# Three stages become one, the filter products go first, and two products wait block by block

## The diff under test

Five edits. The filter's inputs are loaded first, on two queues with semaphores of their own, and its products, sines and taps come ahead of or between the first modulation blocks; three spectra instead of one come before the third modulation block. The router's first products, and the mixer's first output products, wait for each block instead of all eight. In the router stage TensorE and ScalarE mark the end of the stage before the rest of the next stage's head. The last three stages are one: the first duo's scores, maxima and exponentials run inside the projections, and parts of the first two output tiles run inside the end of the attention, in other banks.

```diff
--- before.py
+++ after.py
@@ -497,6 +497,12 @@
         lb_ready, lb_e = sem("lb_ready"), sem("lb_e")
         K_BANKS = (0, 1, 2, 3, 6)
 
+        filt_2, fw3_in = sem("filt_2"), sem("fw3_in")
+
+        def loads_filter(sp):
+            sp.dma_start(zfeat[0:33, :], d["zfeat"]).then_inc(filt_in, 16)
+            sp.dma_start(fw1[0:33, :], d["hy_filt_w1"]).then_inc(filt_in, 16)
+
         def loads_sync(sp, c):
             if c == 0:
                 sp.dma_start(X[:, :, 0:T], d["x"]).then_inc(x_in, 16)
@@ -505,10 +511,10 @@
                 sp.dma_start(X[:, :, T:T2], d["ctx"]).then_inc(ctx_in, 16)
 
         def loads_act(act):
+            act.dma_start(fcol[0:64, :], d["fcol"]).then_inc(filt_2, 16)
+            act.dma_start(fw2[0:64, :], d["hy_filt_w2"]).then_inc(filt_2, 16)
             act.dma_start(cvec[:], d["cvec"]).then_inc(cvec_in, 16)
-            for dst, src in ((zfeat[0:33, :], d["zfeat"]), (fw1[0:33, :], d["hy_filt_w1"]), (fcol[0:64, :], d["fcol"]),
-                             (fw2[0:64, :], d["hy_filt_w2"]), (fw3[0:64, :], d["hy_filt_w3"])):
-                act.dma_start(dst, src).then_inc(filt_in, 16)
+            act.dma_start(fw3[0:64, :], d["hy_filt_w3"]).then_inc(fw3_in, 16)
             act.dma_start(vecs[:], d["vecs"]).then_inc(vecs_in, 16)
             act.dma_start(ident[:], d["ident"]).then_inc(vecs_in, 16)
             act.dma_start(decay, d["decay"]).then_inc(taps_in, 16)
@@ -559,39 +565,40 @@
                     mm.then_inc(k_mm, 1)
 
 
-            pe.wait_ge(filt_in, 16 * 5)
+            pe.wait_ge(filt_in, 16 * 2)
             nc.tensor.matmul(bank[6][0:64, 0:T], fw1[0:33, :], zfeat[0:33, :], start=True, stop=True).then_inc(f_mm, 1)
+            pe.wait_ge(f_sin, 1)
+            pe.wait_ge(filt_2, 32)
+            nc.tensor.matmul(bank[6][0:64, 0:T], fw2[0:64, :], fh[0:64, 0, :], start=True, stop=True).then_inc(f_mm, 1)
             pe.wait_ge(csil_ready, 3)
             mod_rows_pe(pe, 0)
-            mod_cols_pe(pe, 0)
-            pe.wait_ge(f_sin, 1)
-            nc.tensor.matmul(bank[6][0:64, 0:T], fw2[0:64, :], fh[0:64, 0, :], start=True, stop=True).then_inc(f_mm, 1)
             pe.wait_ge(f_sin, 2)
+            pe.wait_ge(fw3_in, 16)
             for t in range(TT):
                 for j in range(2):
                     nc.tensor.matmul(bank[2 * t + j][:], fh[0:64, 1, t * P:(t + 1) * P], fw3[0:64, j * HYW:(j + 1) * HYW],
                                      start=True, stop=True).then_inc(f_mm, 1)
+            mod_cols_pe(pe, 0)
             mod_rows_pe(pe, 1)
             mod_cols_pe(pe, 1)
             pe.wait_ge(taps_in, 32)
             pe.wait_ge(f_taps, 4)
-            spectra(0, 1)
+            spectra(0, 3)
             mod_rows_pe(pe, 2)
             mod_cols_pe(pe, 2)
             norm_sum_pe(pe, H, T2, range(DT))
-            spectra(1, 2)
+            mod_rows_pe(pe, 3)
             norm_spread_pe(pe, T2)
-            mod_rows_pe(pe, 3)
             mod_cols_pe(pe, 3)
-            spectra(2, 5)
+            spectra(3, 5)
 
         def mod_act(act, chain):
+            act.wait_ge(f_lin, 1)
+            nc.scalar.activation(fh[0:64, 0, :], farg[0:64, :], ACT.Sin).then_inc(f_sin, 1)
             act.wait_ge(cvec_in, 16)
             act.wait_ge(csil_ready, 1)
             for blk in range(2):
                 nc.scalar.activation(csil[:, blk, :, 0:2], cvec[:, :, 2 * blk:2 * blk + 2], ACT.Silu).then_inc(csil_ready, 1)
-            act.wait_ge(f_lin, 1)
-            nc.scalar.activation(fh[0:64, 0, :], farg[0:64, :], ACT.Sin).then_inc(f_sin, 1)
             act.wait_ge(f_lin, 2)
             nc.scalar.activation(fh[0:64, 1, :], farg[0:64, :], ACT.Sin).then_inc(f_sin, 1)
             act.wait_ge(x_ready, 1)
@@ -602,15 +609,15 @@
                 act.wait_ge(k_mm, m + 1)
                 nc.scalar.copy(hyk[:, m, :], bank[K_BANKS[m]][:])
 
-            spectrum(0)
+            for m in range(3):
+                spectrum(m)
             std_act(act, T2)
-            spectrum(1)
             for dst, src in SMALL:
                 act.dma_start(dst, src).then_inc(small_in, 16)
             act.wait_ge(lb_e, 1)
             nc.scalar.activation(lbt, lbt, ACT.Exp).then_inc(lb_ready, 1)
             modulate_act(act, mod1, 0, (0, 1))
-            for m in range(2, 5):
+            for m in range(3, 5):
                 spectrum(m)
 
         def mod_dve(dve, chain):
@@ -622,7 +629,7 @@
             C2 = 2 * float(np.pi) - C1
             MAGIC = 1.5 * 2.0 ** 23
             for l in range(2):
-                dve.wait_ge(filt_in, 16 * 5)
+                dve.wait_ge(filt_2, 32)
                 dve.wait_ge(f_mm, l + 1)
                 if l:
                     dve.wait_ge(f_sin, l)
@@ -634,21 +641,20 @@
                 chain.link(nc.vector.scalar_tensor_tensor(out=a, in0=n, scalar=-C1, in1=a, op0=ALU.mult, op1=ALU.add))
                 chain.link(nc.vector.scalar_tensor_tensor(out=a, in0=n, scalar=-C2, in1=a, op0=ALU.mult, op1=ALU.add))
                 nc.vector.tensor_scalar(a, a, -3.1415925, 3.1415925, ALU.max, ALU.min).then_inc(f_lin, 1)
-                if l == 0:
-                    mod_step_dve(dve, 0)
-            dve.wait_ge(x_in, 32)
-            nc.vector.tensor_tensor(X[:, :, 0:T], X[:, :, 0:T], pos, ALU.add).then_inc(x_ready, 1)
-            dve.wait_ge(x_ready, 1)
-            dve.wait_ge(vecs_in, 32)
-
-            lbv = vec("lb").rearrange("p (l n) -> p l n", l=2)
-            chain.link(nc.vector.tensor_tensor(lbc, lbv[:, 0, :], lbv[:, 1, :], ALU.max))
-            nc.vector.tensor_tensor(lbt, lbv, bc(lbc.unsqueeze(1), [P, 2, 8]), ALU.subtract).then_inc(lb_e, 1)
+            mod_step_dve(dve, 0)
             dve.wait_ge(taps_in, 32)
             for t in range(TT):
                 for j in range(2):
                     dve.wait_ge(f_mm, 3 + 2 * t + j)
                     nc.vector.tensor_tensor(hfilt[:, t, j, :], bank[2 * t + j][:], decay[:, t, :], ALU.mult).then_inc(f_taps, 1)
+            dve.wait_ge(x_in, 32)
+            nc.vector.tensor_tensor(X[:, :, 0:T], X[:, :, 0:T], pos, ALU.add).then_inc(x_ready, 1)
+            dve.wait_ge(x_ready, 1)
+            dve.wait_ge(vecs_in, 32)
+
+            lbv = vec("lb").rearrange("p (l n) -> p l n", l=2)
+            chain.link(nc.vector.tensor_tensor(lbc, lbv[:, 0, :], lbv[:, 1, :], ALU.max))
+            nc.vector.tensor_tensor(lbt, lbv, bc(lbc.unsqueeze(1), [P, 2, 8]), ALU.subtract).then_inc(lb_e, 1)
             mod_step_dve(dve, 1)
             mod_step_dve(dve, 2)
             norm_inv_dve(dve, T2)
@@ -677,6 +683,8 @@
 
         def tile_bank(i):
 
+            if i >= P13 + 20:
+                return bank[(i + 2) % NB]
             return bank[4 + i % 2] if N_C5 <= i < P13 else bank[i % NB]
 
         def tile_free(i):
@@ -1576,8 +1584,9 @@
         def out_mixed_pe(pe, m, r):
             b = out_bank[r]
             for j in range(2):
-                pe.wait_ge(ym_done, 8 * m.hf + 8)
                 for k in range(8):
+                    if r == 0 and j == 0:
+                        pe.wait_ge(ym_done, 8 * m.hf + k + 1)
                     mm = nc.tensor.matmul(b[:, j * T:(j + 1) * T], w_q(m, OUT[r], k, j * P, (j + 1) * P), m.ym[:, k, :], start=False, stop=(k == 7), skip_group_check=True)
                 if j == 0:
                     yield
@@ -2097,10 +2106,10 @@
 
         def router_pe(pe):
             head = head_pe(pe)
-            for k in range(DT):
-                pe.wait_ge(hmod, 3 * DT + k + 1)
             for t in range(TT):
                 for k in range(DT):
+                    if t == 0:
+                        pe.wait_ge(hmod, 3 * DT + k + 1)
                     mm = nc.tensor.matmul(bank[0][:, 64 * t:64 * t + 36], H[:, k, t * P:(t + 1) * P], router_w[:, k, :], start=(k == 0), stop=(k == DT - 1))
                 mm.then_inc(rt_mm, 1)
             for t in range(TT):
@@ -2141,6 +2150,7 @@
                     mm = nc.tensor.matmul(bank[half][:, t * NX:(t + 1) * NX], by_lane[rows, t * P:(t + 1) * P], ranked[rows, :],
                                           start=True, stop=True, skip_group_check=True)
             mm.then_inc(lane_mm, 1)
+            stage_mark(pe)
             for _ in head:
                 pass
 
@@ -2158,6 +2168,7 @@
             nc.scalar.activation(ex4, ex4, ACT.Exp).then_inc(rt_e, 1)
             act.wait_ge(rt_x, 2)
             nc.scalar.activation(r3, r3, ACT.Exp).then_inc(rt_e, 1)
+            stage_mark(act)
             head = head_act(act)
             for _ in head:
                 pass
@@ -3177,6 +3188,10 @@
                 c = AT_C + n
                 chunk_wait(pe, c)
                 for j in range(4):
+                    if n == 4 and j == 1:
+                        pe.wait_ge(rope_done, 3)
+                        pe.wait_ge(masks_in, 48)
+                        scores_pe(pe, 0)
                     proj_tile(pe, c, j, h_x, T, j == 3)
                     if n <= 2:
                         turn(4 * n + j - 2)
```

(195 more changed lines are left out.)

## The computation

```python
def first_block(...):                     # per token stream
    mod = silu(c) @ ada_w + ada_b         # 6 shifts, scales and gates; the same for the context
    h = sin(fr1 * (z @ w1 + b1))          # filter of the long convolution: z is 256 x 33
    h = sin(fr2 * (h @ w2 + b2)) @ w3     # 64 hidden, 2 x 512 taps out, times a decay
    kern = rfft(concat(h_fwd, 0, flip(h_bwd[1:])))      # its spectrum, as products with a DFT matrix
    x = x + gate1 * token_mixer(modulate(rms_norm(x)) @ w_in, kern, ...)
    x = x + gate2 * hier_moe(modulate(rms_norm(x)))     # router, 32 experts, 2 per token

def second_block(...):
    x = x + gate * rmsnorm(mlstm_pool_mixer(...))       # (y_m, y_p) @ w_out
    q, k, v, z = split(h @ c_w_in)                      # 16 query heads, 4 key heads of 64
    q, k = rope(q), rope(k)
    p = softmax([q k_window, q k_ctx, sink])            # 256 own and 256 context keys
    x = x + gate * rmsnorm((p v * silu(z)) @ c_w_out)
```

## Baseline

| what | value |
|---|---|
| median of 3 runs | 1622.16 us (1619.38 to 1626.41) |
| profiled execution, its own time | 1622.96 us |
| its span | 1621.2 us, mean granted TensorE clock 0.971 |
| TensorE (PE) busy | 1519.4 us (94%) |
| VectorE (DVE) busy | 489.6 us (30%) |
| ScalarE (ACT) busy | 341.8 us (21%) |
| read from memory | 389.80 MB, 244 GB/s over the span |
| chain that ended last | PE 84%, DMA 8%, DVE 3%, ACT 3% |

### One profiled run, no edit

One profiled execution on the slowest core, in us unless ns is written; L12 is line 12 of the kernel. 1 busy time (PEld: TensorE's weight loads), 2 busy tenths in 40 slices (PEclk: granted clock), 3 DMA queues, 4 the chain that ended last, 5 costly groups with the idle time before them and its releaser, 6 DMA issues.

```text
span 1621.2 us, 22208 instructions
## 1 busy us (share of the span) xinstructions
PE 1519.4 (94%) x9391; PEld 1056.9 (65%) x9391; DVE 489.6 (30%) x1242; ACT 341.8 (21%) x699; POOL 4.1 (0%) x8
## 2 busy tenths in 40 slices
PE   6999999999899989988899999999999999999897
PEld 3655689888775544635366665458676776888666
DVE  2200076433234421222123000027452241022571
ACT  2311151211122211122110000023222222021571
POOL 0000000000000000000000000000000000000000
PEclk8999999999889999999999999999999999999999
DMA  9989722222368999999999999972222423323100
GB/s 375 418 348 367 283 108 79 104 104 95 119 253 343 417 420 406 415 388 374 419 377 413 420 415 397 409 305 96 100 104 104 156 104 110 150 104 116 53 1 26
DMA packets 54161, 397.07 MB, mean 245 GB/s; under 512 B 6343, under 2 KB 13672, under 8 KB 16296
## 3 DMA queue, kind: packets, MB, share of 16 engines
q1 hardware_dynamic: 40384, 341.85, 52.4%
q10 hardware_dynamic: 13096, 51.64, 8.1%
q0 software_dynamic: 576, 2.10, 0.3%
HBM read 389.80 MB, written 5.77 MB: 244 GB/s over the span
## 4 chain that ended last, share of the span: by engine, by line
PE 84%; DMA 8%; DVE 3%; ACT 3%; issue 1%; SPq 1%; ACTq 0%; DVEq 0%; PEldq 0%; PEld 0%
PE bank L695 17%; PE bank L1443 13%; PE bank L1458 8%; PE bank L2457 8%; PE bank L2474 4%; PE bank L1581 4%; PE bank L1573 3%; DMA ring<-in_moe_w_up 3%; PE bank L529 3%; PE bank L2443 2%; DMA ring<-in_moe_w_gate 2%; DMA work<-in_ada_w 2%; PE bank L726 2%; PE bank L1149 2%; PE bank L1163 2%
## 5 line engine op out<-in xcount | busy, mean ns | idle before, releaser
L695 PE MATMUL bank<-H,ring 128*128 128x256 f32 (+1 forms) x960 | 245.1, 412 | 1.0 <-ACTq L295 0.7
L695 PEld LDWEIGHTS bank<-H,ring 128*128 128x128 f32 x960 | 181.4, 191 | 52.8 <-issue 28.8
L2457 PE MATMUL bank<-ring,work 128*32 128x512 f32 (+1 forms) x712 | 149.0, 634 | 22.7 <-DMA ring<-in_moe_w_gate 8.0
L1443 PE MATMUL bank<-H,work 128*128 128x256 f32 x512 | 117.8, 389 | 0.0
L1443 PE MATMUL bank<-H,ring 128*128 128x256 f32 x512 | 116.4, 388 | 0.0
L1443 PEld LDWEIGHTS bank<-H,work 128*128 128x128 f32 x512 | 98.5, 195 | 19.3 <-issue 5.9
L2457 PE MATMUL bank<-work 128*32 128x512 f32 (+1 forms) x312 | 109.2, 636 | 0.8 <-DMA work<-in_moe_w_up 0.8
L1443 PEld LDWEIGHTS bank<-H,ring 128*128 128x128 f32 x512 | 99.5, 195 | 14.1
L2457 PEld LDWEIGHTS bank<-ring,work 128*32 128x32 f32 (+1 forms) x712 | 40.1, 123 | 97.3 <-issue 71.4
L1458 PE MATMUL bank<-ring,H 128*128 128x512 f32 x192 | 83.4, 593 | 0.0
L2474 PE MATMUL bank<-ring,work 128*32 128x512 f32 (+1 forms) x312 | 69.1, 596 | 0.7 <-issue 0.7
(11 more groups left out here) (446 smaller groups left out, 1991.8 us busy)
## 6 DMA issues: line engine op xcount, KB each, us to landing
ring<-in_moe_w_gate SPq DMA_DIRECT2D x46, 1024.0 KB, 12.3
ring<-in_moe_w_up SPq DMA_DIRECT2D x43, 1024.0 KB, 12.1
ring<-in_moe_w_down SPq DMA_DIRECT2D x39, 1024.0 KB, 13.1
work<-in_ab_w_in ACTq DMA_DIRECT2D x28, 1024.0 KB, 10.3
ring<-in_ab_w_in SPq DMA_DIRECT2D x14, 2048.0 KB, 7.4
work<-in_moe_w_down SPq DMA_DIRECT2D x25, 1024.0 KB, 14.7
work<-in_ada_w SPq DMA_DIRECT2D x12, 2048.0 KB, 15.7
ring<-in_w_in SPq DMA_DIRECT2D x12, 2048.0 KB, 9.9
```

The costliest lines, as they stand in the source:

```text
L695: mm = nc.tensor.matmul(tile_bank(i)[:, 0:n], weight(c, k, j * P, (j + 1) * P), rhs(k), start=(k == 0), stop=(k == kt - 1))
L1443: mm = nc.tensor.matmul(b[:, j * T:(j + 1) * T], w_k(m, n, k, at, at + P), H[:, k, m.s], start=(k == 0), stop=(k == DT - 1), skip_group_ch ...
L2457: mm = nc.tensor.matmul(bank[b][rows, :], gath[:, k, rows], half_slot[(load_at[n + half] + e) % NHALF][:, (k % 4) * 512:(k % 4 + 1) * 512] ...
```

## On the chip

Run time went down by 0.79%.

The changed kernel took 1609.05 us (median of 4 runs, 1608.24 to 1612.71) against 1622.59 us before (4 runs, 1619.38 to 1626.41): a ratio of 0.9921, 95% interval 0.9899 to 0.9944. By that ratio the change saves 12.8 us (the two medians lie 13.5 us apart): a small gain, but clear of the noise. The profiled execution took 1608.81 us; its span is 14.2 us shorter than before.

The account below looks back on a forecast made before the run. TensorE was taken to bound the kernel (busy 94% of the span), so only its idle, waiting or movable stretches counted: 4.4 + 3.2 + 2.2 + 2.5 + 2.1 = 14.4 us, giving 1608 us, range 1602 to 1615.

Parts of the forecast that it names:

- First stage: Early filter products fill idle time; fourth modulation block starts near 41 us, about 1.2 us less follows: 4.4 us saved.
- Router: Router passes: with block-by-block waits the first half runs beside the modulation, about 3.2 us saved.
- The prediction's rival: Modulation and expert loads, DMA-paced, absorb 7.6 us; table switches eat the attention's gain; 4.3 us left, 1618 us; same: 0.11.
- Mixer output: Mixer's output products: TensorE's wait for all eight mixed blocks, 1366.68 to 1369.12 us, yields 2.2 us.
- Last stages: Last three stages: scores start about 2.5 us sooner; output products fill waits at the end, 2.1 us.

## Review

### Why the prediction was right in its sum and wrong in two of its steps

The prediction was 1608 us, from a sum of 14.4 us; the measured gain is 12.8 us (ratio 0.9921; by the medians 1622.59 to 1609.05 us). The main cause of the outcome is the router stage: from the last norm sum ahead of it to the first product behind the first expert's transposes it became 7.8 us shorter (52.10 to 44.33 us). Of that 4.75 us come from the early end-of-stage marks, which the prediction did not price, and 3.0 us are left for the waits block by block. The merged last stages gave 4.0 us and the mixer output 1.6 us; the first stage, from which 4.4 us were expected, lost 2.4 us in the first pair of traces and 0.7 us in the second. These shares are read from traces; the kernel's times, which spread by 2 to 12 us from run to run, are too wide to confirm them one by one.

That the sum came out near the measured gain is largely luck: a saving of 4.4 us that turned out a loss, and a saving of 4.75 us that was left out, all but cancel.

- **First stage, predicted 4.4 us saved: wrong in sign.** The step that failed was the start of the fourth modulation block, put near 41 us, with 1.2 us less behind it; the block started at 46.49 us instead of 44.22, and from there to the projections it took 13.84 us instead of 13.69. The second block cannot start before its weights land, at 26.3 to 27.2 us with the filter's products early, and with the products in their old place it started at 27.2 to 27.9 us; so moving them forward only turned their time into a wait of 8.48 us. Then the edit puts two more spectra ahead of the third block, not one as the prediction counted: three (10.67 us) stood there instead of one (3.61 us). The weights of the third block would have allowed it at 35.4 us; it started at 42.09 us. The norm sum and the fourth block follow it, and at the end ScalarE still modulates while TensorE waits 2.2 us for it. With only the order of the spectra put back, the projections start at 58.13 us instead of 60.33; with the whole first stage put back, at 57.83 us, and the kernel took 0.9903 of the time before, against 0.9921 (the intervals overlap). All traces with the new order start them at 58.73 to 60.33 us, all with the old one at 57.83 to 58.13 us.
- **The DMA had no time to give.** In the changed kernel TensorE stands still from 18.7 to 27.1 us while the DMA engines move 405 GB/s. The rows below give the stretch; its length, busy us and instructions of PE, PEld, DVE, ACT and POOL; granted clock, DMA share and GB/s. The granted clock is the share of TensorE's full speed that the chip allowed: 1.00 is 2.4 GHz, 0.50 is 1.2 GHz, and what lies between is a mean of the two.

```profile
18.70:27.10 8.40, 0.00 (x0) 0.00 (x0) 5.28 (x8) 0.00 (x0) 0.00 (x0) 0.68 1.01 405
27.10:31.20 4.10, 3.64 (x64) 2.96 (x64) 0.29 (x1) 1.03 (x2) 0.00 (x0) 0.50 1.10 421
31.20:42.00 10.80, 10.78 (x25) 4.79 (x25) 0.17 (x1) 4.40 (x9) 0.00 (x0) 0.97 1.02 432
```

  The Trainium skill, DMA: Bandwidth & Descriptors, "Where 436 GB/s comes from", gives a ceiling of 435 GB/s for the path on this chip, and says that between the chip's memory and its on-chip buffer a lower limit of about 358 GB/s binds. The rows above, at 405 to 432 GB/s, agree with the ceiling and not with the lower limit; the measurement decides. The middle row shows that behind the wait the block ran at a granted clock of 0.50 and took 3.64 us. That is not shown to be a cost of the wait: the same block took 2.94 us in the first trace of the kernel before, but 3.64 us in the second, with no wait ahead of it.
- **Router, predicted 3.2 us: right in size, and only half of the story.** The products start 7.39 us behind the norm sum instead of 10.19, 2.8 us sooner. The other edit there was left out of the sum: TensorE and ScalarE mark the stage's end before they work on the rest of the next head. Before, VectorE sat idle for 9.13 us, ready to make the selection for the first expert, until the others' marks came; then TensorE waited 3.04 us for it and ran the transposes at a mean granted clock of 0.67 in 5.47 us, where the changed kernel has 1.00 and 3.73 us. With the early marks left out, the idle 9.13 us and the wait of 3.04 us were back, and the stretch from the norm sum to the product behind those transposes took 49.08 us, with them 44.33 us. The kernel took 1612.65 us without them, against 1609.05 and 1611.48 us with them.
- **The loads do not absorb it: right.** The prediction's rival was that the loads of the experts' weights set the pace and swallow what the router gains. The router's stretch and the experts' behind it together took 657.5 to 659.9 us in the traces with both router edits, 663.9 us without the early marks, and 665.1 and 666.7 us in the kernel before.
- **Mixer output, predicted 2.2 us: 1.6 us.** Of the wait of 2.44 us in front of the mixer's second group of output products 0.88 us stay. In every trace with the edit the stretch that ends with this wait takes 159.20 or 159.21 us, without it 160.76 and 160.78.
- **Last stages, predicted 4.6 us: 4.0 us.** The scores of the fourth duo start 2.16 us sooner, counted from the first separate projection tile (66.32 us instead of 68.48); the end gives the other 1.8 us. With the three stages apart again, the stretch took 168.67 us instead of 163.58, of which about 1.1 us are put to the clock. The extra switches of ScalarE's tables (1.28 us each) show as a wait of 0.82 us of VectorE; the stretch gained its 4.0 us all the same.
- **The profiled executions differ partly by chance too.** They are 14.2 us apart, of which 3.4 us are two groups of 32 products in the mixer at a lower clock, in a part that the change does not touch. A second trace of each kernel shows it the other way round: 6.91 us each in the kernel before, 8.59 and 8.57 us in the changed one. The Trainium skill, TensorE: Matmul & The Clock Gate, Part 1, says that what watches the activity is not started with the kernel, and that one kernel shows more or fewer slow products from run to run; these traces agree with the second, and no run here shows the first.

### What to carry to other kernels

Moving work into idle time pays only if something behind that idle time can start sooner: look first at what the next step waits for (here weights, with the DMA already at 405 GB/s). A hand-made end-of-stage barrier holds back the engine that is ready first: look for an engine that idles before a boundary and whose first work in the next stage another engine waits for. When a forecast sum fits, check its terms one by one; here two wrong ones hid each other. Before a difference of a few microseconds between two traces is given to an edit, compare the stretches without an edit, and trace each kernel twice.

### What the runs showed of the hardware

- The same 32 products took 6.91 or 8.59 us in traces of one and the same kernel. TensorE had waited in pieces just before in all of them (busy for 4.84 of 6.80 us in the slow case below, 4.85 of 6.80 in the fast one); in the slow ones the granted clock fell to 0.5 (1.2 GHz) as they began. In the first trace of the kernel before, and then in that of the changed kernel, it is 0.80 and 1.00 in the mean over the 32 products (the second row of each):

```profile
1162.80:1169.60 6.80, 4.84 (x21) 3.60 (x21) 5.42 (x11) 1.54 (x3) 0.00 (x0) 1.00 0.00 1
1169.60:1178.20 8.60, 8.60 (x34) 7.27 (x33) 2.13 (x7) 0.00 (x0) 0.00 (x0) 0.80 0.01 2
```

```profile
1157.80:1164.60 6.80, 4.85 (x21) 3.60 (x21) 5.42 (x11) 1.54 (x3) 0.00 (x0) 1.00 0.00 1
1164.60:1171.50 6.90, 6.90 (x34) 6.07 (x33) 2.13 (x7) 0.00 (x0) 0.00 (x0) 1.00 0.01 2
```

- In the traces with the new order of the spectra TensorE pauses in the fourth modulation block, after 51 of 64 products, for 0.3 to 1.2 us, and waits for nothing that the trace shows; with the old order it does not. What it is stays open; it accounts for part of the spread of the first stage (58.73 to 60.33 us), and so for part of what the new order lost.
